# Two transformer stacks on one core: GpSimd instead of VectorE makes 19 of 24 gate-weight rests per layer

### What is the reference?

```python
o_b = rwkv7_time_mix(pb, ...)                 # branch 1, the recurrent one
gates = jax.nn.sigmoid(pg.reshape(b, s, 4, 1024) + gate_b[l])      # pg = h @ w_in[:, G0:]
merged = gates[:, :, 0] * (o_a @ w_branch[l, 0])
merged = merged + gates[:, :, 1] * (o_b @ w_branch[l, 1])
merged = merged + gates[:, :, 2] * (o_c @ w_branch[l, 2])
merged = merged + gates[:, :, 3] * (o_d @ w_branch[l, 3])
x = x + merged @ w_out[l]
```

### What was edited?

GpSimd makes the rests 5 to 23 of each layer: rest m+2 ahead of its merge step of tile m (rests 5 to 17, counted through branches 0 and 3), and rests 18 to 23 after its last merge step. VectorE makes rests 0 to 4, as before, and none in the recurrent stage. TensorE waits for a semaphore of either engine.

```diff
+        AHEAD, FIRST_RESTS = 2, 5
...
-                eng.wait_ge(sem("gate_low"), q + 1)
+                l, at = divmod(q, GATES)
+                if at < FIRST_RESTS:
+                    eng.wait_ge(sem("gate_low"), FIRST_RESTS * l + at + 1)
+                else:
+                    eng.wait_ge(sem("gate_low_pool"), (GATES - FIRST_RESTS) * l + at - FIRST_RESTS + 1)
...
+            def gate_rest(l, q):
+
+                n = gate_units[GATES * l + q]
+                eng.wait_ge(sem("gate_high"), GATES * l + q + 1)
+                tt_(weight_low[:, slot_of[n], :], ring[:, slot_of[n], :], gate_high(q).bitcast(F32),
+                    ALU.subtract).then_inc(sem("gate_low_pool"), 1)
...
                 for m in range(KD):
+                    ahead = {0: m, 3: KD + m}.get(b, -AHEAD) + AHEAD
+                    if ahead >= FIRST_RESTS:
+                        gate_rest(l, ahead)
                     copied_out(("branch", l, m, b))
...
                 for b in (0, 3):
                     gated(l, b)
+                for q in range(2 * KD + AHEAD, GATES):
+                    gate_rest(l, q)
...
-                    gate_rest(l, (5, 13)[half])
...
-                    for q in ((6, 7), (14,))[half]:
-                        gate_rest(l, q)
...
-                    gate_rest(l, (8, 15)[half])
-                    head_inverse(RW, behind={2 + half: lambda: gate_rest(l, (9, 16)[half]), 4 + half: lambda: gate_rest(l, (10, 17)[half])})
+                    head_inverse(RW)
...
-                        gate_rest(l, (11, 12, 18, 20)[2 * half + c])
...
-                        if half == 1:
-                            gate_rest(l, 19)
...
-                group_norm(YT, oB, 64e-5, lambda: gate_rest(l, 21), lambda: gate_rest(l, 22))
-                gate_rest(l, 23)
+                group_norm(YT, oB, 64e-5)
```

### What did one profiled run look like?

The page is one execution under the profiler, slowest core; times in us unless marked ns, Lnnn a source line. Parts: engine busy times, 40 slices in busy tenths (PEclk is TensorE's granted clock), DMA queues, the critical chain, the costliest instruction groups (busy, mean ns, idle before and its releaser), DMA issues.

```text
span 3473.6 us, 69683 instructions
## 1 busy us (share of the span) xinstructions
PE 3393.0 (98%) x24714; PEld 3070.1 (88%) x24714; DVE 2452.4 (71%) x5105; ACT 1631.6 (47%) x3275; POOL 323.6 (9%) x438
## 2 busy tenths in 40 slices
PE   8999999999999999999999999999999999999998
PEld 7879899988888998889988888888889888888887
DVE  6734457665434866537998888888538998888887
ACT  5153355433423743235555555555445555555554
POOL 0212000020210000000370000000000550000000
PEclk9999999999999999989999999999999999999999
DMA  8633378864335976234337887777444258787875
GB/s 231 177 90 94 110 220 268 239 178 136 87 93 155 270 233 162 62 88 138 111 101 195 196 196 191 197 195 186 106 132 151 84 135 195 193 194 194 195 195 135
DMA packets 644022, 565.20 MB, mean 163 GB/s; under 512 B 62027, under 2 KB 589402, under 8 KB 643546
## 3 DMA queue, kind: packets, MB, share of 16 engines
q1 hardware_dynamic: 638564, 542.16, 59.1%
q0 software_dynamic: 4960, 19.93, 1.7%
q10 hardware_dynamic: 278, 0.08, 0.0%
HBM read 550.52 MB, written 9.44 MB: 161 GB/s over the span
## 4 chain that ended last, share of the span: by engine, by line
PE 88%; DVE 7%; ACT 2%; issue 1%; DMA 1%; SPq 0%; POOL 0%; DVEq 0%; ACTq 0%; POOLq 0%
PE bank L1461 15%; PE bank L878 15%; PE bank L856 14%; PE bank L1481 7%; PE bank L1475 7%; PE bank L1478 7%; PE bank L899 4%; PE bank L1411 3%; PE bank L1436 2%; PE bank L852 2%; DVE uT L3331 2%; PE bank L1390 1%; PE bank L1270 1%; PE bank L967 1%; PE bank L1421 1%
## 5 line engine op out<-in xcount | busy, mean ns | idle before, releaser
L1461 PE MATMUL bank<-t_high,u_parts 128*128 128x256 f32 x3072 | 424.8, 280 | 1.3 <-ACT u_parts L2200 1.3
L1461 PEld LDWEIGHTS bank<-t_high,u_parts 128*128 128x128 f32 x3072 | 403.2, 188 | 20.9 <-ACT u_parts L2200 3.0
L3370 DVE TENSOR_TENSOR v_low<-ring,v_high 128x512 fp32r<-128x512 f32 x512 | 337.0, 690 | 59.7 <-ACT v_high L2212 35.4
L1481 PE MATMUL bank<-v_low,w_high 128*128 128x512 f32 x1024 | 323.1, 397 | 0.0
L1475 PE MATMUL bank<-v_high,w_high 128*128 128x512 f32 x1024 | 318.8, 392 | 0.9 <-ACT v_high L2212 0.9
L2212 ACT ACTIVATE v_high<-ring 128x512 fp32r<-128x512 f32 x512 | 299.2, 620 | 38.3 <-PE bank L1481 38.2
L1478 PE MATMUL bank<-v_high,w_low 128*128 128x512 f32 x1024 | 316.1, 390 | 0.0
L2415 POOL TENSOR_SCALAR uT<-cst,selT 128x128 f32<-128x128 f32 x256 | 188.2, 744 | 1312.7 <-ACT selT L2137 1308.4
L2200 ACT ACTIVATE u_parts<-bank 128x512 fp32r<-128x512 f32 x384 | 219.9, 594 | 191.3 <-DVE bank L3342 188.3
L1764 ACT ACTIVATE arena<-bank 128x256 f32<-128x256 f32 (+1 forms) x270 | 103.8, 387 | 437.7 <-PE bank L856 242.2
L856 PE MATMUL bank<-hT,ring 128*128 128x256 f32 (+2 forms) x1232 | 277.6, 382 | 8.3 <-DVE hT L2640 6.1
(11 more groups left out here) (467 smaller groups left out, 6423.7 us busy)
## 6 DMA issues: line engine op xcount, KB each, us to landing
ring<-in_peer_v SPq DMA_DIRECT2D x256, 512.0 KB, 4.5
ring<-in_peer_u SPq DMA_DIRECT2D x768, 128.0 KB, 4.3
ring<-in_w_in SPq DMA_DIRECT2D x128, 512.0 KB, 4.1
ring<-in_mlp_up SPq DMA_DIRECT2D x64, 512.0 KB, 4.2
uT<-in_mod_w SPq DMA_DIRECT2D x64, 512.0 KB, 5.1
ring<-in_mlp_down SPq DMA_DIRECT2D x64, 512.0 KB, 4.4
ring<-in_peer_u SPq DMA_DIRECT2D x64, 512.0 KB, 3.8
arena<-in_mod_w POOLq DMA_DIRECT2D x32, 512.0 KB, 4.9
```

Of the source, the lines that this page charges most:

```text
L1461: ins = eng.matmul(PB[6 + b][:, 0:S], u_parts[:, part, k * P:k * P + P], moving[:, k, :], start=(n == 0), stop=(n == len(products) - 1))
L1481: ins = eng.matmul(PB[2 * tt + q][:, :], w_high[:, b, t], v_low[:, j % 4, d], start=False, stop=last)
L3370: tt_(v_low[:, j % 4, d], ring[:, 2 + j % 4, d], v_high[:, d].bitcast(F32), ALU.subtract).then_inc(sem("vL_ready"), 1)
```

### What were the times without the change?

| | |
|---|---|
| time, median of 3 runs | 3479.36 us (3476.62 to 3481.1) |
| the profiled execution | 3475.42 us, span 3473.6 us |
| busy PE / DVE / ACT / POOL | 98% / 71% / 47% / 9% |
| all 48 rests on VectorE (L2807) | 1225 ns median of one |
| waits of TensorE for VectorE, 230 to 420 us | 2.8 us (L1270, 2 times), 2.0 us (L1304, 2 times) |
| gate products that start with little between them | 267.54, 272.14, 276.74, 281.34 us |

### What was predicted before the run?

The prediction took TensorE to set the end of the recurrent stage. Late last rests (+2 us for two layers) plus 0.5 us where gates follow each 4.6 us led to 3482 us, range 3477 to 3490 us.

### What happened to the run time?

Run time stayed within half a per cent, up by 0.34%.

The kernel became slower: 3489.58 us against 3477.30 us, medians of 20 runs each, ratio 1.0034 with a 95% interval of 1.0027 to 1.0040. That is 12 us. The profiled execution after took 3492.28 us, with a span of 3490.4 us.

What follows compares the result with a forecast made beforehand.

Steps and rivals of the forecast that it cites:

- The likeliest case: Whole kernel: time stays within 0.2% of the kernel before, chance 0.83; slower by over 0.2% had 0.14.
- TensorE sets the end: Recurrent stage: TensorE runs nearly without a gap, so most of VectorE's 19 subtractions per layer (1.23 us each) cost nothing.
- The sum of +2 us for two layers and 0.5 us for the dense stretch of gates: Recurrent stage: branch products start about 1 us later per layer, +2 us; gates each 4.6 us add 0.5 us.
- the dense stretch of gates: Where gates follow each 4.6 us: a rest and two merge instructions sum to 5.3 us; 0.5 us added.
- A rest on GpSimd takes 3.6 us: GpSimd's subtraction: estimated at 3.6 us, from 1.78 us for one half as large.
- The last rest delays the last gate: Layer end: rest at about 420.3 instead of 418.4, gate product ends at 423.2, branch products about 1 us later.
- VectorE's result comes 1.2 us earlier: Layer end, before the scaling: 1.2 us gained per layer, of which TensorE can use at most 0.6 to 0.8 us.
- The worse side: Both places, last gate and dense stretch: at 4.5 us per rest they lose 2 us in each layer, about 3488 us.

### Why the time fell inside the range, and for the wrong reason

The main cause: VectorE's recurrent chain, which TensorE follows, has instructions that read both operands from SBUF, and each of them that starts while GpSimd makes a rest stands until that rest has ended. With the change the state product, the link of the chain that updates the state, took 1.11 to 1.90 us in place of 0.42, and TensorE's waits for it rose from 3.9 to 7.9 us. With the state sum left in PSUM, so that this product reads one operand there, it took 0.42 us beside the same rests, the wait was 4.2 us, and the two recurrent stages lost 3.91 us in place of 12.65. With only four rests of each layer on GpSimd, those over a link that TensorE waits for, the stages lost 10.87 us; with the other 15 on it and these four back on VectorE, 0.56 us.

The Trainium skill states this rule in "SBUF — State Buffer", section "Who interferes with whom": a VectorE instruction with two SBUF inputs contends with a GpSimd instruction that reads SBUF, and whichever issues second is blocked until the first is done. The trace agrees: the state product ended 0.28 us behind the rest's end, and instructions with an input in PSUM kept their 0.42 and 0.68 us. The same section says that copies and tensor-scalar instructions can also contend, in a faster mode with two ports; here a group of four tensor-scalar instructions between SBUF tensors took 3.06 us beside a rest in place of 1.31, though no run tells the mode.

How the stages' 12.65 us are made up, by the traces: TensorE stood idle 6.7 us longer and was busy 6.0 us longer. Idle time: 4.0 us are longer waits for the state product (7.9 less 3.9), 2.1 us are waits for the mask sum, another link with two SBUF operands, ahead of block products that did not wait before, and 1.0 us lies at the ends of the two layers; the mask sum's other wait is 0.3 us shorter. Busy time: three products right behind a wait ran in part at 1.2 GHz, 3.57 for 1.93, 4.55 for 3.07 and 3.51 for 1.93 us, together 4.7 us; the other 1.3 us are not traced to single products. With the state sum in PSUM the granted clock behind the first of these waits was 1.00 again, in place of 0.72. Outside the stages the two traced executions differ by another 4 us (16.8 us in all), and the cause of that is open.

Point by point:

- The forecast was a loss of about 2.5 us; 12.3 us were measured. That 3489.58 us lies inside the range of 3477 to 3490 us is luck: its upper part stood for late rests of 4.5 us, which did not come. The likeliest case, no change beyond 0.2%, didn't come either: it is 0.34%, to which I had given 0.14.
- TensorE sets the end, and VectorE's subtractions were made in time that nobody waited for. Right: with 15 of the 19 subtractions of each layer off VectorE, and the four that collide back on it, the two stages took 359.38 us against 358.82.
- The sum of +2 us for two layers and 0.5 us for the dense stretch of gates. This is the step that failed: it gave the move only two prices, the lateness of the last rest and of the rests in the dense stretch. It asked when GpSimd's result is there, and not what GpSimd's instruction does to VectorE while it runs, a term left at nothing. Late rests held TensorE for 1.3 us, 0.6 and 0.7 at the two last gates; longer waits for VectorE's links inside the chain and slow products behind them cost 10.8 us.
- A rest on GpSimd takes 3.6 us, estimated from one of half the size at 1.78 us. Mis-sized: the median is 2.35 us. The mean of 1.78 hid a spread from 1.26 to 2.33 us; twice the shortest would have been 2.5 us.
- The last rest delays the last gate and with it the branch products by 1 us. Half right: the gate waited 0.64 us for the rest that ended at 426.88, and was done at 430.13. But the branch products then waited 0.45 us more for VectorE's output, because the scaling had stood beside the same rest. TensorE's idle time at this place is 1.1 us in each layer in place of 0.6. From these times I estimate that without the stand the gate would still have held the branch products until about 430.1, in place of 430.58; no run took the stand away and left the rest late.
- Freed of the last rest, VectorE's result comes 1.2 us earlier. Wrong by the mechanism of the main cause: the 1.23 us were saved and 1.75 us (3.06 less 1.31) given to the stand.
- The worse side, 4.5 us for a rest beside a busy VectorE. It had the two engines in each other's way, but the wrong one paying: GpSimd's rests stayed between 2.34 and 2.91 us, VectorE's short links were drawn out.

### What carries over to other kernels?

Before elementwise work goes from VectorE to GpSimd, look at which VectorE instructions will run beside it: those with both operands in SBUF can stand for the whole length of the GpSimd instruction, those with an operand in PSUM didn't here. An engine's slack says that its work can go elsewhere, not that its chain tolerates a neighbour; here a link of 0.42 us that TensorE waited for cost more, once it was drawn out, than a subtraction of 1.23 us that nobody waited for. If work must go to GpSimd, place it away from the chain's links, or leave an operand of the link in PSUM; shorter pieces also cut the stand, but here they made some rests late (3.0 us).

### What did the runs show of the hardware that was not expected?

- A 128x1024 fp32 subtraction took 2.35 us (median) on GpSimd and 1.23 us on VectorE; four pieces of 128x256 took 0.73 us each.
- The order of start decides who stands. In the change's first layer GpSimd's first rest, at 274.23, took 2.91 us, 0.01 us behind the start of a VectorE instruction with both operands in SBUF; the VectorE instruction that started at 274.82, inside this rest, then took 2.87 us in place of 1.21 (0.68 with no GpSimd instruction beside it). The second layer shows the same, 2.91 and 2.87 us.
- Behind a wait of TensorE of 2.5 us, in a stretch of small products, the mean granted clock was 0.72 in the next 6 us; with that wait back at 1.1 us, it stayed at 1.00. Behind a wait of 1.7 us it was 0.72 in the first layer and 1.00 in the second.
- Two kernels whose recurrent stages took equal time to 0.7 us differed by 3 and by 8 us (by the ratios) in the whole, with the difference outside the stages and its cause open.
